# Half of the columns of each gathered expert input fetched from a DRAM table by indirect DMA and turned, in place of selection products

### What is the reference?

```python
xb = x_pad[rows]                                    # the tokens of one expert, gathered
return (jax.nn.silu(xb @ w1[e]) * (xb @ w3[e])) @ w2[e]
...
return jax.ops.segment_sum(out * row_gate[:, None], row_token, num_segments=T + 1)[:T]
```

### What does the change do?

Columns 512 to 1023 of the gathered inputs no longer come from gather products.

- GpSimd adds the high and low parts of those columns to `whole_rows` (three additions of 128x512), and SP stores them into a DRAM table of 384 rows of 2 KB, behind the loads that it issues there.
- VectorE writes `token_ids`: the number of each token, once for each tile.
- In a round, behind Y1 of slot 0 and ahead of H of slot 1, TensorE runs two new jobs, I for slot 0 and I for slot 1 of the next round. Each has three products of `sel` with the two columns of `token_ids`, which give the token's number for each place. VectorE reads each into `row_of_place` (int32). The jobs stand in `JOBS`, so they take part in the alternation of the two banks.
- GpSimd waits for each of the two, and issues an indirect DMA of 128 rows of 2 KB to `fetched`.
- G2 and G3 are now four 128x128 f32 transposes each, of `fetched`. TensorE waits for both fetches ahead of G2. The copies to `xg` stay. G0 and G1 stay, and so do the four gather jobs ahead of the first round (G0 kind).
- TensorE's wait for the next round's `sel` moves from the gathers to the first I job.
- GpSimd has its own loop over the rounds now.

```diff
@@ GpSimd, ahead of the experts
+            for t in range(NT):
+                banks.emptied(pool, ("h2", t, 1))
+            pool.wait_ge(s_out.sem, 96)
             expert_work["gpsimd"](pool)
...
+FROM_ROWS = D // 2
...
-    JOBS = [("H", 0, 0), ("HT", 0, 0), ("S", 1, 0), ("Y", 0, 0), ("Y", 0, 1), ("H", 1, 0), ("HT", 1, 0)] + GATHERS + \
+    JOBS = [("H", 0, 0), ("HT", 0, 0), ("S", 1, 0), ("Y", 0, 0), ("Y", 0, 1), ("I", 0, 0), ("I", 1, 0), ("H", 1, 0),
+            ("HT", 1, 0)] + GATHERS + \
            [("S", 0, 0), ("Y", 1, 0), ("Y", 1, 1)]
...
+        def turn_rows(j, out):
+            for i in range(2):
+                at = (2 * j + i) * P - FROM_ROWS
+                for a_ in range(2):
+                    last = nc.tensor.transpose(out[:, (2 * i + a_) * P:(2 * i + a_ + 1) * P], fetched[:, a_, at:at + P], ident[:, :])
+            last.then_inc(s_filled, 1)
+
+        def rows_of_places(a_, out):
+            for t in range(NT):
+                ins = mm(out[:, 0:2], lhsT=pair_selection(a_, t), rhs=token_ids[:, t, :], start=t == 0, stop=t == NT - 1)
+            return ins
...
                     for job in GATHERS:
-                        gather(job[2], open_bank(job))
+                        out = open_bank(job)
+                        if job[2] < 2:
+                            gather(job[2], out)
+                            continue
+                        if job[2] == 2:
+                            pe.wait_ge(s_fetched, 32 * q + 32)
+                        turn_rows(job[2], out)
...
+                if a_ == 0 and not last:
+                    if first:
+                        pe.wait_ge(s_ids, 1)
+                    pe.wait_ge(s_sel, q + 2)
+                    for i in range(2):
+                        close_bank(rows_of_places(i, open_bank(("I", i, 0))))
...
+            elif what == "I":
+                ins = v.tensor_copy(row_of_place[:, a_:a_ + 1], ps[:, 0:1])
...
+        for t in range(NT):
+            ins = ts(token_ids[:, t, :], iota[:, 2 * P:2 * P + 1].to_broadcast([P, 2]), float(t * P), None, ALU.add)
+        ins.then_inc(s_ids, 1)
...
     def gpsimd_part(pool):
         for t in range(NT):
+            nc.gpsimd.tensor_tensor(whole_rows[:, t, :], h2[HI][:, t, FROM_ROWS:].bitcast(F32), h2[LO][:, t, FROM_ROWS:].bitcast(F32),
+                                    ALU.add).then_inc(s_whole, 1)
+        pool.wait_ge(s_stored, 16 * NT)
+
+        def fetch(q, kind):
+            for a_ in range(2):
+                pool.wait_ge(s_read["dve"], read(q, "dve", ("I", a_, 0), kind))
+                pool.wait_ge(s_read["dve"], read(q, "dve", ("I", a_, 0), kind))
+                pool.sem_inc(s_row, 1)
+                nc.gpsimd.indirect_dma_start(
+                    fetched[:, a_, :], None, rows[:, :],
+                    bass.IndirectOffsetOnAxis(ap=row_of_place[:, a_:a_ + 1], axis=0)).then_inc(s_fetched, 16)
+
+        fetch(0, "first")
+        n2 = count(pool, 1)
+        with pool.Fori(1, n2) as q:
+            fetch(q, "mid")
+
+        for t in range(NT):
             pool.wait_ge(s_gated, t + 1)
...
         sp.dma_start(fg_row[:, :], a["final_g"].rearrange("(a n) -> a n", a=1).to_broadcast([P, D])).then_inc(s_fg, 16)
+        for t in range(NT):
+            sp.wait_ge(s_whole, t + 1)
+            sp.dma_start(rows[t * P:(t + 1) * P, :], whole_rows[:, t, :]).then_inc(s_stored, 16)
         sp.wait_ge(s_read["dve"], read(0, "dve", ("X", 0, 4), "first"))
```

More of the change, by code:

```diff
@@ L2639, in expert_tiles @@
         sb("final_gain", P, D),
+        sb("token_ids", P, NT, 2, dt=F32R),
+        sb("row_of_place", P, 2, dt=mybir.dt.int32),
+        sb("fetched", P, 2, D - FROM_ROWS),
+        sb("whole_rows", P, NT, D - FROM_ROWS),
     ])
@@ L2658, in experts @@
     gated = spare[:, NT * D:2 * NT * D].rearrange("p (t n) -> p t n", t=NT)
+    token_ids, row_of_place, fetched, whole_rows = (tiles[n] for n in ("token_ids", "row_of_place", "fetched", "whole_rows"))
+    rows = nc.dram_tensor("token_rows", (T, D - FROM_ROWS), F32, kind="Internal").ap()
+    s_whole, s_stored, s_ids = sem("whole_rows_ready"), sem("token_rows_stored"), sem("token_ids_ready")
+    s_fetched, s_row = sem("rows_fetched"), sem("row_of_place_seen")
     s_filled = sem("job_filled")
@@ L2690, in readers @@
         kind, _, i = job
-        return {"H": ("act", "dve"), "HT": ("act",), "S": ("act",), "S0": ("act",), "Y": ("act", "dve"), "X": ("dve",), "B": ("act",),
+        return {"H": ("act", "dve"), "HT": ("act",), "S": ("act",), "S0": ("act",), "Y": ("act", "dve"), "X": ("dve",), "B": ("act",), "I": ("dve",),
                 "G": (("act",), ("dve",))[i % 2], "G0": (("act",), ("dve",))[i % 2]}[kind]
```

### What did one profiled run look like?

How to read it: one execution, slowest core, us unless ns; L and a number is a source line. 1 busy time by engine, 2 the same in 40 slices (tenths; PEclk the granted TensorE clock), 3 DMA queues, 4 the chain that set the end, 5 groups by cost and what they waited for, 6 DMA issues and landing times.

```text
span 1453.2 us, 21489 instructions
## 1 busy us (share of the span) xinstructions
PE 1414.5 (97%) x8214; PEld 1014.5 (70%) x8214; DVE 554.2 (38%) x1116; ACT 430.1 (30%) x1020; POOL 273.1 (19%) x212
## 2 busy tenths in 40 slices
PE   6999999999999989999999999999999999999996
PEld 2795898989988986889987865555455555555552
DVE  3477243875255576434221373111111121111114
ACT  3232221322544362223320322223222232222223
POOL 0440324314054642553141000000000000000001
PEclk9999999999999999999999999999999999999998
DMA  9440422214202439321136343999999999999981
GB/s 377 166 131 27 133 70 105 88 59 145 75 16 85 160 131 361 104 87 59 59 102 196 119 186 151 419 421 402 373 363 378 359 373 378 379 379 378 376 333 44
DMA packets 104386, 310.52 MB, mean 214 GB/s; under 512 B 9216, under 2 KB 69376, under 8 KB 75776
## 3 DMA queue, kind: packets, MB, share of 16 engines
q1 hardware_dynamic: 97984, 306.46, 55.3%
q10 hardware_dynamic: 6336, 3.15, 0.8%
HBM read 306.44 MB, written 3.15 MB: 213 GB/s over the span
## 4 chain that ended last, share of the span: by engine, by line
PE 93%; DVE 2%; DMA 2%; ACT 1%; POOL 0%; issue 0%; SPq 0%; POOLq 0%; DVEq 0%
PE banks L595 20%; PE banks L627 19%; PE banks L2826 16%; PE banks L2863 8%; PE banks L2735 7%; PE banks L2727 7%; PE banks L1016 4%; DMA ring<-in_ada_w 2%; PE banks L602 2%; PE banks L1162 1%; PE banks L853 1%; PE banks L678 1%; PE banks L746 1%; PE banks L1210 1%; PE banks L2746 1%; PE banks L741 1%
## 5 line engine op out<-in xcount | busy, mean ns | idle before, releaser
L2826 PE MATMUL banks<-w,xg 128*64 128x512 f32 (+1 forms) x1312 | 234.0, 595 | 0.0
L2826 PEld LDWEIGHTS banks<-w,xg 128*64 128x64 f32 (+1 forms) x1312 | 73.5, 127 | 154.0 <-issue 134.9
L627 PE MATMUL banks<-hT,ring 128*128 128x192 f32 x792 | 137.8, 327 | 0.8 <-DVE late L1764 0.8
L627 PEld LDWEIGHTS banks<-hT,ring 128*128 128x128 f32 x792 | 129.6, 190 | 3.2 <-DVE late L1764 1.1
L3132 POOL TENSOR_TENSOR x<-x,w 128x512 f32<-128x512 f32 x3 | 4.2, 1429 | 655.7 <-DVE w L3111 655.7
L2863 PE MATMUL banks<-w,hidT 128*64 128x512 f32 (+1 forms) x656 | 120.7, 597 | 0.3 <-ACT hidT L2903 0.3
L2735 PE MATMUL banks<-y,selT 128*128 128x512 f32 x384 | 104.3, 407 | 0.0
L627 PE MATMUL banks<-x,combos 128*128 128x192 f32 x528 | 97.4, 328 | 2.6 <-ACT late L1320 2.6
L627 PE MATMUL banks<-x,ring 128*128 128x192 f32 x528 | 97.0, 327 | 0.9 <-ACT late L1327 0.9
L3002 DVE TENSOR_TENSOR y<-banks,y 128x512 fp32r<-128x512 f32 x66 | 45.6, 691 | 133.1 <-ACT y L2919 133.1
L2735 PEld LDWEIGHTS banks<-y,selT 128*128 128x128 f32 x384 | 67.3, 189 | 37.6 <-issue 26.2
(11 more groups left out here) (461 smaller groups left out, 2090.2 us busy)
## 6 DMA issues: line engine op xcount, KB each, us to landing
w<-in_exp_w SPq DMA_DIRECT2D x198, 1024.0 KB, 8.9
ring<-in_w_in SPq DMA_DIRECT2D x46, 1024.0 KB, 5.1
ring<-in_ada_w SPq DMA_DIRECT2D x24, 1024.0 KB, 7.8
ring<-in_w_branch SPq DMA_DIRECT2D x8, 1024.0 KB, 6.1
ring<-in_w_out SPq DMA_DIRECT2D x4, 1024.0 KB, 6.5
arena<-in_sh_w SPq DMA_DIRECT2D x3, 1024.0 KB, 7.9
x<-in_x_sample SPq DMA_DIRECT2D x4, 512.0 KB, 8.5
arena<-in_t_last_layer SPq DMA_DIRECT2D x1, 1024.0 KB, 8.3
```

What stands on the lines that cost most here:

```text
L627: last = mm(out, lhsT=w[:, k, :], rhs=tokens[:, k, :], start=start and k == 0, stop=k == KD // 2 - 1, skip_group_check=not start)
L2826: ins = mm(ps[lo:hi, :], lhsT=xg[:, k, a_ * P + lo:a_ * P + hi], rhs=w13[:, a_, u, :, k, :], start=k == 0, stop=k == KD - 1)
```

### How long did it take before?

| | us |
|---|---|
| median of 3 runs | 1456.57 |
| lowest, highest | 1455.64, 1459.07 |
| the profiled execution | 1455.05 |
| its span | 1453.2 |
| granted clock of TensorE, mean | 0.992 |

### Did it help?

Slower: a run takes 0.98% more time than it did.

The changed kernel takes 1470.54 us in the median of 4 runs (1468.04 to 1471.86), against 1457.82 for the kernel before beside it (1455.64 to 1459.15): +12.7 us, a ratio of 1.0098, 95% interval 1.0078 to 1.0118. The profiled execution has a span of 1470.0 us against 1453.2. The difference of the spans, 16.8, is larger than that of the medians, and the trace says why: H of the first round starts at 880.36 in place of 877.20, and 3.2 us of the difference lie ahead of everything that the change touches. In other executions of kernels that are the same up to there, that H starts at 875.5 to 879.5, so this part is no effect of the change.

The account below looks back on a forecast made before the run. TensorE was taken to set the pace, with transfers close behind. Mid rounds +0.77 us (2.06 lost, 1.29 gained) 15 times, +11.6, and the first round's +1.65 made +13.2, forecast 1469 us, range 1459 to 1493.

Parts of the forecast that it names:

- What bounds the kernel: Expert rounds: TensorE sets the pace; weights come in time, transfers have 3.5 us of room in a round.
- The exchange of products: G2 and G3 of each round: 24 gather products out, 8 transposes in, gain 1.29 us a round.
- a stall of 0.61: Ahead of G3: it waits for VectorE's copy of G1 to free the bank, 0.61 us off the gain.
- The index jobs: Ahead of H of slot 1: second job waits for VectorE's read of Y1, loss 2.06 us a round, 0.68 work.
- The sum of the mid rounds: 15 mid rounds: 2.06 less 1.29 makes +0.77 us each, +11.6 in all.
- The first round: First round: late `sel` holds the index jobs, H of slot 1 2.94 us late, less 1.29: +1.65.
- rival (b): Rounds, ahead of H: the clock falls, about 1.5 us more in each, +24, 1493 us; chance 0.08.
- The total: Whole kernel: 11.6 + 1.65 = +13.2 us, forecast time 1469 us.
- The fetches: Ahead of G2: landing in 8.9 us or less within 11.06, hidden at no cost, some 2 us to spare.
- (a): Ahead of G2: the fetch comes late, each us late costs 16; 1485 to 1605 us; chance 0.15.
- (c): Rounds: no change, the thin products are as good as free, 1457 to 1459 us; chance 0.06.
- (d): Ahead of H of slot 1: faster, Y1's read does not hold the second index job, -7.5, 1449 us; chance 0.05.

Follow-up runs that it names:

- The kernel with one fetch: Changed kernel with both fetches made in the first round only, later rounds turning the same rows again; 1468.27 us, ratio 1.0097.
- the kernel with three quarters: Kernel with index products between outputs, split scatter and plain first round, now taking columns 256 to 1023 from the table, scatter split two by two; 1433.73 us, ratio 0.9839.
- the kernel with turns only: Changed kernel without the index jobs, fetching fixed rows 0 to 127 after VectorE's read of Y1; 1433.80 us, ratio 0.9874.
- +2.07 alone: Changed kernel without GpSimd's fetches, index jobs kept, G2 and G3 gather products again; 1493.59 us, ratio 1.0267.
- the longer first index job: Changed kernel with the three products of the first index job made three times, six products more a round; 1470.68 us, ratio 1.0102.
- the late fetch: Changed kernel with GpSimd issuing the fetches only when H of slot 1 is done; one run, 1611.49 us against 1455.79 for the kernel before.
- the last step of this series: Kernel with three quarters of the columns from the table, now all 1024, scatter products in pairs between the turning jobs; 1486.60 us, ratio 1.0196.

### Why the prediction came out as it did

**What bounds the kernel.** TensorE's order, with transfers close behind. The kernel with one fetch leaves the bytes away and gains nothing, and up to the kernel with three quarters each step that took work or a wait off TensorE's path made the rounds shorter, down to 32.05, where the DMA engines are full.

**The exchange of products.** Forecast -1.29 a round, with a stall of 0.61 ahead of G3. Measured -1.43 in the change, -1.36 alone; the stall is 0.58. Loads run ahead of products by different amounts at the two H. Counted by H's first products (1096.53, 1112.54, 1130.83 against 1086.73, 1100.72, 1120.33 before), the change has -1.32 here and +2.02 for the index jobs, the same sum. The price of a transposition from the run of twelve held: four loads in 0.47.

**The index jobs.** Forecast +2.06, by Y1's read brought from under H onto the path. Measured +2.14 in the change and +2.07 alone, and the longer first index job shows that it is the read and not the products. The step was worked out from two read times and one rule of the list of jobs, and it decided the sign.

**The sum of the mid rounds.** +0.77 each, +11.6; measured +0.71, +10.7.

**The first round** is the term that was mis-sized: +1.65 forecast, +3.07 measured. I had taken the 21.70 of before as a full-speed value, though it holds the 1.5 us of half clock that I had put down for rival (b). In the changed kernel that stretch ran at full speed, so the index jobs and the wait for `sel` cost 1.96 + 1.5 = 3.5 us there, not 2.94: the wait is as forecast, but the six index loads ran at half clock and took 1.35 us in place of 0.68. The first 5 us of H of slot 1 ran at half clock too, so that the gain of 1.43 became a loss of 1.11. So rival (b) did happen, once, in the first round, and in none of the 15 others. In those, full products stand right ahead of the thin ones; that this is the reason is not shown. As for the Trainium skill's rule that transposes do not count as activity ("TensorE: Matmul & The Clock Gate", section "Part 4: PE-mode transpose"), the traces neither show nor refute it: at 1.00 in every mid round, eight transposes amid full products did no harm.

Nor is 3.07 a fixed price. The first round, with the same work for TensorE, takes 44.1 us in the kernel with one fetch, 2.7 above the 41.5 of before. Up to H of slot 1 it takes 23.7 in two of the kernels with the same jobs, and 26.4 and 26.5 in two others, according to where the half clock fell. A term of this stage can be forecast only as a range of some microseconds.

**The total** was 0.9 too high in the mid rounds and 1.4 too low in the first. That 13.2 and the measured 12.7 (11.4 to 17.2 by the interval) lie so close is in part luck; the 10.7 of the mid rounds is what the working earned.

**The fetches.** Costed at nothing by the 8.9 us of the weights, with some 2 us to spare: 8.0 us measured, and 1.6 to spare in the round shown, 0.8 in the tightest. The guess by the nearest row was good, but the margin was barer than it looked. The price of the Trainium skill ("DMA: Bandwidth & Descriptors", section "Anatomy of one DMA — SWDGE (gpsimd) path"), 2.6 us for one fetch, is not what this kernel shows: with the engines busy for 0.97 of a round no fetch landed in under 6.8 us. Here the measurement decides. By an estimate from that figure the margin would have looked like 6 us. With the DMA engines busy for 0.36 (892 to 897.5 us in the kernel with turns only, its first round) the two fetches landed in 3.6 us, closer to that price of the Trainium skill.

**The rivals.** (a) did not occur in the change, and its price was too low: each us late was put at 16 us in all, but the late fetch cost 9.8 in the round shown for 7.3 of waiting, because the clock falls too. (c) and (d) are excluded by the timeline: the second index job waits for Y1's read.

### What carries over to other kernels?

A job with a trifle of work is priced by what the banks make it and its successor wait for: here 0.68 us of products cost 2.1 a round, because two banks in strict turn tied them to a read that had been hidden. Put such a job where its bank's last reader is long done: that brought the round from 34.31 to 33.47. Scatter products in the stall of G3 brought it to 32.90, and with the first round left plain a loss of 1% had become a gain of 0.6%; with three quarters of the columns from the table it is 1.6%. Before moving work to transfers, sum up the bytes of a round against the rate at which the engines are full, and ask how late the data may come: the last step of this series failed by a fetch that was needed 1.4 us sooner and landed 3 us later.

### What was not expected of the hardware?

- GpSimd takes 0.94 us to issue an indirect DMA of 128 rows, and 0.30 lie between two. The landing time depends on the load more than on the bytes: 256 KB took 3.6 us where the engines were busy for 0.36 and 8.0 in the rounds of the change, at up to 1.01; 384 KB with full engines took 7.9. But 512 KB took 10.0. All are medians; single fetches of 256 KB took 3.2 to 9.9 us.
- The engines ran for 450 us at 419 GB/s and busy without a gap, and TensorE never waited for weights, though these landed 14.7 us after their issue in place of 8.9.
- A half clock in the first round wandered from one place to another between the kernels, lasted from 3.4 to 17.1 us at a time, and was absent in one execution. A difference of 1 to 3 us in such a stretch is not to be put down to an edit without looking at the granted clock.
